# First stage of a hybrid encoder block on 8 cores: norm vector, first key block, row tiles and function table handled otherwise

### Which function is being tuned?

```python
h = rmsnorm(x, attn_norm_g[l])                      # x: (4, 4096, 2048) float32
z = h @ w_in[l]
c_q, c_kv, k_rope, gate_b, gate_c, sc_h = jnp.split(z, split_points, axis=-1)
...
kv = (rmsnorm(c_kv, kv_a_norm_g[l]) @ w_kv_b[l]).reshape(b, s, MLA_HEADS, QK_NOPE_DIM + V_HEAD_DIM)
k_pe = apply_rope(k_rope[:, :, None, :], cos, sin)
...   # attention, gated short convolution, output projection, ConvFFN, final norm
```

### Which lines change?

The norm vector is loaded as one row, spread over the partitions by four matmuls with a column of ones and copied from PSUM to `gbc`. The first key block of 512 is cut into two of 256, with up to four units behind a tail in that stretch. The row tiles use three buffers, the third in the room of the first part of `wq4`, which therefore loads in two parts, the last 7 of its 16 slices after tile 10 has arrived, the first 9 after tile 29 has been scaled. The `wkv` loads wait for tile 0 and not for tile 1. The next rope table is issued right behind the evacuation of unit r, no longer behind the head of the third tile of a block. ScalarE runs one square root on constants ahead of everything.

```diff
@@ -79,19 +79,28 @@
 SPAIR, OBANK, MISC = (0, 2), (4, 5), (6, 7)
 NXT = 33
 
+KBLOCKS = [(0, 256), (256, 256)] + [(512 * i, 512) for i in range(1, 8)]
+NKB = len(KBLOCKS)
+
+XBUF = [i % 3 for i in range(30)] + [0, 1, 0]
+
 
 def kv_plan(turns):
 
 
-    steps = [("head", 0, None), ("head", 1, None)]
+    steps = [("gain", None, [turns.take(ALL) for _ in range(4)]), ("head", 0, None), ("head", 1, None)]
     todo, pending = [], []
+    last_tile = {(c0 + n) // 128 - 1: b for b, (c0, n) in enumerate(KBLOCKS)}
 
     def pump(n):
         for u in pending:
             steps.append(("evac",) + u)
+            if u[0][1] == "r" and u[0][0] + 1 < NKB:
+                steps.append(("table", u[0][0] + 1, None))
         pending.clear()
         for _ in range(n):
-            if todo:
+
+            if todo and (todo[0][0], {"n": 3, "d": "r"}.get(todo[0][1])) not in [p for p, _ in pending]:
                 kb, u = todo.pop(0)
                 f = turns.take(ALL)
                 steps.append(("unit", (kb, u), f))
@@ -101,10 +110,15 @@
         if i + 2 < NXT:
             steps.append(("head", i + 2, None))
         steps.append(("tail", i, [turns.take(ALL) for _ in range(4)]))
-        pump(2)
-
-        if i % 4 == 3:
-            todo.extend((i // 4, u) for u in ("r", 0, 1, 2, 3, "d", "n"))
+
+        if i < 4:
+            if i in last_tile:
+                todo.extend((last_tile[i], u) for u in ("r", 0, 1, 2, 3, "d", "n"))
+            pump(4)
+        else:
+            pump(4 if i < 6 else 2)
+            if i in last_tile:
+                todo.extend((last_tile[i], u) for u in ("r", 0, 1, 2, 3, "d", "n"))
     while todo or pending:
         pump(1)
     return steps
@@ -253,6 +267,7 @@
     fin = sb("fin", [128, 3, 8], F32)
     edge = sb("edge", [128, KC, 2], BF16)
     junk = sb("junk", [128, 512], BF16)
+    ones_row = sb("ones_row", [1, 128], F32)
 
     aA = place[0] = (place[0] + 31) // 32 * 32
     aA2 = aA + 32768
@@ -276,14 +291,18 @@
     rstdb = sb("rstdb", [128, 512], F32)
     ktb = sb("ktb", [128, 512], F32)
     kt = sb("kt", [128, 512], F32)
-    assert place[0] <= aB
+    assert place[0] <= aB - 1024
+    place[0] = aA2
+    xt2 = sb("xt2", [128, D], F32)
+    grow = sb("grow", [1, D], F32)
+    assert place[0] <= aA3
     place[0] = aB
     wkv = sb("wkv", [128, 5, KC, 128], BF16)
     hsk = [sb("hsk%d" % i, [128, D], BF16) for i in range(3)]
     assert place[0] <= aC
     place[0] = aC
     kropeT = sb("kropeT", [128, SEQ], BF16)
-    xt = [sb("xt%d" % i, [128, D], F32) for i in range(2)]
+    xt = [sb("xt%d" % i, [128, D], F32) for i in range(2)] + [xt2]
     place[0] = aC2
     ckvf = sb("ckvf", [128, 4, 512], F32)
     place[0] = aC3
@@ -398,15 +417,17 @@
     const_set = signal("const_set")
     twin_in = signal("twin_in", 16)
     gbc_in = signal("gbc_in", 16)
+    grow_in = signal("grow_in", 16)
+    gbc_done = signal("gbc_done")
     msk_in = signal("msk_in", 16)
     sq_done = signal("sq_done")
     rs_done = signal("rs_done")
     rc_done = signal("rc_done")
     hs_done = signal("hs_done")
     dve_step = signal("dve_step")
-    x_in = ring("x_in", 2)
+    x_in = ring("x_in", 3)
     wkv_in = ring("wkv_in", 5)
-    wq4_in = signal("wq4_in", 16)
+    wq4_in = ring("wq4_in", 2)
     ktb_in = signal("ktb_in", 16)
     sqb_done = signal("sqb_done")
     kv_scaled = signal("kv_scaled")
@@ -493,6 +514,10 @@
         c = kv_cols(i // 4) + 128 * (i % 4)
         return slice(c, c + 128)
 
+    def block_cols(b):
+        c = kv_cols(KBLOCKS[b][0] // 512) + KBLOCKS[b][0] % 512
+        return slice(c, c + KBLOCKS[b][1])
+
     def tile_rows(i):
         return 4 if i == NXT - 1 else 128
 
@@ -541,40 +566,49 @@
             t.then_inc(filled[f.bank], 1)
 
     def pe_kv(pe):
-        pe.wait_ge(const_set.sem, const_set.at("ident_bf"))
         for what, ix, f in plan_kv:
-            if what == "tail":
+            if what == "gain":
+                pe.wait_ge(const_set.sem, const_set.at("ones_row"))
+                pe.wait_ge(grow_in.sem, grow_in.at())
+                for q in range(4):
+                    mm = pe.matmul(ps[f[q].bank][:, :], ones_row[0:1, :], grow[0:1, 512 * q:512 * q + 512],
+                                   start=True, stop=True)
+                    mm.then_inc(filled[f[q].bank], 1)
+            elif what == "tail":
+                if ix == 0:
+                    pe.wait_ge(const_set.sem, const_set.at("ident_bf"))
                 pe_transposes(pe, "kv", ix, tile_rows(ix), hsk[ix % 3], f)
             elif what == "unit":
                 kb, u = ix
+                k0, n = KBLOCKS[kb]
                 if u == "r":
                     pe.wait_ge(wkv_in[4].sem, wkv_in[4].at())
-                    for g in kv_tails[4 * kb + 3][1::2]:
+                    for g in kv_tails[(k0 + n) // 128 - 1][1::2]:
                         pe.wait_ge(emptied[g.bank], g.turn)
                 pe_wait_bank(pe, f)
                 if u == "n":
                     for m in range(4):
                         pe.wait_ge(sqb_done.sem, sqb_done.at(kb, m))
-                        mm = pe.matmul(ps[f.bank][:, :], ones_bf[:, :], sqb[:, m, :], start=m == 0, stop=m == 3)
+                        mm = pe.matmul(ps[f.bank][:, 0:n], ones_bf[:, :], sqb[:, m, 0:n], start=m == 0, stop=m == 3)
                 elif u == "d":
                     r = kv_units[kb, "r"]
                     pe.wait_ge(emptied[r.bank], r.turn)
                     pe.wait_ge(twin_in.sem, twin_in.at())
-                    mm = pe.matmul(ps[f.bank][:, :], twin[:, :], kt[:, :], start=True, stop=True)
+                    mm = pe.matmul(ps[f.bank][:, 0:n], twin[:, :], kt[:, 0:n], start=True, stop=True)
                 else:
                     if kb == 0 and u != "r":
                         pe.wait_ge(wkv_in[u].sem, wkv_in[u].at())
                     c0 = 512 if u == "r" else u * 128
-                    h0 = kv_cols(kb)
                     for k in range(KC):
-                        mm = pe.matmul(ps[f.bank][:, :], wkv[:, c0 // 128, k, :], hT[:, k, h0:h0 + 512],
+                        mm = pe.matmul(ps[f.bank][:, 0:n], wkv[:, c0 // 128, k, :], hT[:, k, block_cols(kb)],
                                        start=k == 0, stop=k == KC - 1)
                 mm.then_inc(filled[f.bank], 1)
 
     def pe_in(pe):
         for g in kv_tails[31][1::2] + kv_tails[32][1::2]:
             pe.wait_ge(emptied[g.bank], g.turn)
-        pe.wait_ge(wq4_in.sem, wq4_in.at())
+        for i in range(2):
+            pe.wait_ge(wq4_in[i].sem, wq4_in[i].at())
         n = 0
         for what, ix, f in plan_in:
             if what == "q":
@@ -801,14 +835,17 @@
 
     def ring_free(kb):
 
-        return kv_units[{2: 0, 3: 1, 6: 2, 7: 3}[kb], 3] if kb in (2, 3, 6, 7) else None
+        return kv_units[{2: 1, 3: 2, 6: 3, 7: 4}[kb], 3] if kb in (2, 3, 6, 7) else None
 
     def act_kv(act):
+
+        act.wait_ge(const_set.sem, const_set.at("ones_f"))
+        act.activation(fin[:, 0, 0:1], ones_f[:, :], AF.Sqrt)
         for what, ix, f in plan_kv:
             if what == "head":
-                act.wait_ge(x_in[ix % 2].sem, x_in[ix % 2].at(ix))
+                act.wait_ge(x_in[XBUF[ix]].sem, x_in[XBUF[ix]].at(ix))
                 rows = tile_rows(ix)
-                act_norm(act, "kv", ix, xt[ix % 2][:rows, :], rows, hsk[ix % 3], kv_tails[ix - 3][3] if ix >= 3 else None)
+                act_norm(act, "kv", ix, xt[XBUF[ix]][:rows, :], rows, hsk[ix % 3], kv_tails[ix - 3][3] if ix >= 3 else None)
             elif what == "tail":
                 kb, t = ix // 4, ix % 4
                 if t == 0 and ring_free(kb):
@@ -820,23 +857,24 @@
                         emptied[f[q].bank], 1)
             elif what == "evac":
                 kb, u = ix
+                k0, n = KBLOCKS[kb]
                 if u == "n":
                     act.wait_ge(filled[f.bank], f.turn)
                     if kb:
                         act.wait_ge(kv_recip.sem, kv_recip.at(kb - 1))
-                    act.activation(rsb[:, :], ps[f.bank][:, :], AF.Sqrt, scale=1.0 / 512, bias=EPS).then_inc(
+                    act.activation(rsb[:, 0:n], ps[f.bank][:, 0:n], AF.Sqrt, scale=1.0 / 512, bias=EPS).then_inc(
                         emptied[f.bank], 1)
                 elif u == "d":
                     act.wait_ge(filled[f.bank], f.turn)
-                    act.copy(kropeT[:, kb * 512:(kb + 1) * 512], ps[f.bank][:, :]).then_inc(emptied[f.bank], 1)
+                    act.copy(kropeT[:, k0:k0 + n], ps[f.bank][:, 0:n]).then_inc(emptied[f.bank], 1)
                 elif u != "r":
                     act.wait_ge(filled[f.bank], f.turn)
                     if kb:
                         act.wait_ge(kv_scaled.sem, kv_scaled.at(kb - 1, u))
                         g = kv_units[kb - 1, "n"]
                         act.wait_ge(filled[g.bank], g.turn)
-                    act.activation(sqb[:, u, :], ps[f.bank][:, :], AF.Square).then_inc(sqb_done.up(kb, u), 1)
```

(72 more changed lines are left out.)

### What did one profiled run look like?

The page is one execution under the profiler, slowest core; times in us unless marked ns, Lnnn a source line. Parts: engine busy times, 40 slices in busy tenths (PEclk is TensorE's granted clock), DMA queues, the critical chain, the costliest instruction groups (busy, mean ns, idle before and its releaser), DMA issues.

```text
span 3692.3 us, 64289 instructions; the slowest of 8 cores (3684.4 to 3692.3 us)
## 1 busy us (share of the span) xinstructions
PE 3590.4 (97%) x25406; PEld 2208.3 (60%) x25406; DVE 1261.8 (34%) x1610; ACT 1384.4 (37%) x2144; POOL 310.1 (8%) x248
## 2 busy tenths in 40 slices
PE   5899999999999999999999999999999999999998
PEld 2445555677777777744466666654446666665444
DVE  4663434323222222156533333320004433332003
ACT  4652000466666666722244444420114444442001
POOL 0000000000000000000012222210002222121000
PEclk9999999999999999999999999999999999999999
DMA  8423322100000000746634644357655754334644
GB/s 206 160 90 63 57 47 46 30 2 2 2 2 2 2 2 2 132 123 164 177 69 81 103 78 78 71 115 158 133 128 147 179 101 81 75 75 81 143 79 123
DMA packets 89826, 314.42 MB, mean 85 GB/s; under 512 B 39864, under 2 KB 40248, under 8 KB 62392
## 3 DMA queue, kind: packets, MB, share of 16 engines
q0 software_dynamic: 22464, 168.31, 25.9%
q1 hardware_dynamic: 67072, 142.00, 12.7%
HBM read 428.24 MB, written 50.34 MB: 130 GB/s over the span
## 4 chain that ended last, share of the span: by engine, by line
PE 93%; DMA 3%; DVE 2%; ACT 1%; issue 1%; DVEq 0%; SPq 0%; ACTq 0%; POOLq 0%
PE psall L745 33%; PE psall L773 16%; PE psall L603 9%; PE psall L683 7%; PE psall L660 6%; PE psall L662 6%; PE psall L719 3%; PE psall L724 3%; DMA xt<-xall 2%; PE psall L570 2%; PE psall L585 2%; PE psall L633 1%; PE psall L625 1%; PE psall L619 1%; ACT hsk L795 1%
## 5 line engine op out<-in xcount | busy, mean ns | idle before, releaser
L745 PE MATMUL psall<-h2T,wu 128*128 128x342 bf16 x8448 | 1232.5, 308 | 5.3 <-DVE h2T L1226 4.4
L745 PEld LDWEIGHTS psall<-h2T,wu 128*128 128x128 bf16 x8448 | 818.3, 97 | 419.6 <-issue 6.0
L896 ACT ACTIVATE PT<-psall 128x768 bf16<-128x768 f32 (+1 forms) x768 | 568.4, 741 | 311.2 <-PE psall L662 303.1
L773 PE MATMUL psall<-wdn,actT 128*128 128x512 bf16 x2816 | 608.1, 379 | 0.0
L773 PEld LDWEIGHTS psall<-wdn,actT 128*128 128x128 bf16 x2816 | 275.5, 98 | 332.0
L660 PE MATMUL psall<-QhN,KhT 128*128 128x384 bf16 (+1 forms) x1536 | 460.9, 309 | 1.6 <-ACT PT L896 1.4
L662 PE MATMUL psall<-QhR,kropeT 128*128 128x384 bf16 (+1 forms) x1536 | 461.2, 309 | 0.0
L1235 DVE SCALAR_TENSOR_TENSOR tg<-ug,ctab,tg 128x1024 f32<-128x1024 f32 x88 | 113.0, 1284 | 766.5 <-ACT tg L964 766.5
L683 PE MATMUL psall<-Vh,PT 128*128 128x129 bf16 x4352 | 374.0, 220 | 0.1
L683 PEld LDWEIGHTS psall<-Vh,PT 128*128 128x128 bf16 x4352 | 306.5, 98 | 83.4 <-issue 0.9
L603 PE MATMUL psall<-hT,win 128*128 128x410 bf16 (+1 forms) x1920 | 334.1, 336 | 0.0
(11 more groups left out here) (144 smaller groups left out, 2574.6 us busy)
## 6 DMA issues: line engine op xcount, KB each, us to landing
wu<-w_up POOLq DMA_DIRECT2D x88, 1024.0 KB, 8.9
wdn<-w_dn POOLq DMA_DIRECT2D x32, 1408.0 KB, 13.4
xt<-xall SPq DMA_DIRECT2D x32, 1024.0 KB, 6.2
xo<-xall SPq DMA_DIRECT2D x16, 1024.0 KB, 10.7
x_kept<-xo SPq DMA_DIRECT2D x16, 1024.0 KB, 11.3
win<-w_chb POOLq DMA_DIRECT2D x24, 512.0 KB, 5.5
wo<-w_o POOLq DMA_DIRECT2D x4, 2048.0 KB, 39.9
xb<-x_kept SPq DMA_DIRECT2D x32, 256.0 KB, 6.9
```

Of the source, the lines that this page charges most:

```text
L745: mm = pe.matmul(ps[fl.bank][:, 0:n], wu[wi][:, half, k, :], h2T[:, k, c0:c0 + n], start=k == 0, stop=k == KC - 1)
L773: mm = pe.matmul(ps[fl.bank][:, :], actT[:, c, t * 128:(t + 1) * 128], wdn_at(p, fb * NQ + q)[:, i, :], start=c == 0, stop=c == NUP - 1)
L896: act.activation(PT[slot][:, :, 0:n], psall[:, a:a + 2, 0:n], AF.Exp, scale=SCALE).then_inc(exp_done.up(m), 1)
```

### How fast was the old version?

| | |
|---|---|
| time, median of 3 runs | 3693.42 us (3693.26 to 3697.13) |
| the profiled execution's own time | 3693.86 us |
| its span, slowest core | 3692.3 us (cores 3684.4 to 3692.3) |
| granted TensorE clock, mean of each core | 0.992 to 0.994 |
| PE busy | 3590.4 us (97%) |
| DVE, ACT, POOL busy | 34%, 37%, 8% |
| first matmul of the next stage (L585) begins | 268.64 us |
| PE busy in 0 to 20, 20 to 40, 40 to 60, 60 to 80, 80 to 100 us | 1.87, 5.01, 8.43, 19.05, 14.46 us |
| PE busy in 100 to 150, 150 to 200, 200 to 250 us | 41.82, 45.68, 45.54 us |
| moved by the DMA in 0 to 270 us | 42.05 MB, mean 156 GB/s |

### What was expected?

The prediction took a nearly idle TensorE behind full queues to bound the first 55 us, then the plan's order at 27.5 us per block. 30 us won minus 3 lost gave 27 us less: 3666 us, range 3644 to 3684 us.

### Did it help?

The kernel now needs 0.82% more time.

| | before | after |
|---|---|---|
| time, median | 3693.42 us (3693.26 to 3697.13, 3 runs; 3695.28 us with a fourth of 3794.9 us) | 3724.44 us (3722.79 to 3726.71, 4 runs) |
| ratio after to before | | 1.0082, 95% interval 1.0066 to 1.0098 |
| span of the profiled execution | 3692.3 us | 3722.2 us (cores 3715.0 to 3722.2) |
| granted TensorE clock, by core | 0.992 to 0.994 | 0.987 to 0.988 |
| next stage begins, slowest core | 268.5 us | 299.7 us |

The kernel became about 30 us slower, and all of it is in the stage that was changed: on the slowest core the span grew by 29.9 us and the stage by 31.2 us. Lines of the kernel after are 33 to 57 further down (L570 became L603, L1056 L1103, L1404 L1459, L585 L619).

The account below looks back on a forecast made before the run.

Parts of the forecast that it names:

- a block may stay at 27 to 28 us ... a loss of about 3 us in all: Later key blocks of the first stage: with the table moved ahead, the third buffer drains once per block, losing about 3 us.
- TensorE begins on two tiles, kt of the block of tiles 4 to 7 at about 70 us, the rest of the stage 30 us ahead: Start of the first stage: TensorE begins at about 25 to 30 us, that kt stands at 70 not 100 us.
- I expect no gain from three buffers there: Later key blocks of the first stage: the third row buffer drains once in each block, so it gains nothing.
- the later stages are untouched: Stages after the changed one: no gain or loss, so the sum is 30 minus 3, 27 us less.
- the 15.82 us wait for a row tile with wq4 in flight: First stage, at 78.74 us in the kernel before: this 15.82 us wait for a tile mostly goes.
- the strongest way to the other side: Six later blocks grow to 33 us by the drained buffer, 33 us lost against 30 won: 3696 us; slower by over 0.2%: 0.03.
- the 30 us of gain: First stage: kt of the block of tiles 4 to 7 at about 70 us, not 100, puts the rest 30 us ahead.

### Why was the prediction wrong?

The forecast was 3666 us, 27 us faster; measured were 3724.44 us, 0.8% slower. The main cause is the new place of the rope table's load in SyncE's queue: moved alone in the kernel before, it cost some 40 us. Two marks are used below: kt, VectorE's product of the rope unit with the rope table, which comes once in each key block, and the end of the first stage, taken as the first matmul of the next one (median of the cores). A tile's head is its load, its norm on ScalarE and its scaling on VectorE; its tail is its 16 transposes on TensorE and their copies; a unit is one of the seven pieces of TensorE's work on a key block.

- **The step that failed: "a block may stay at 27 to 28 us ... a loss of about 3 us in all".** The load of the next row tile sits behind the rope table's in SyncE's queue, and the table must wait until kt has been made from the single buffer. That moving the table ahead by one tile would drain the row buffers was seen; its size was not. This is the main cause of the slowdown. Moved alone in the kernel before, the table's new place took the time from about 3696 to 3736.5 us (ratio 1.0101, interval 1.0078 to 1.0124) and the stage's end from 262.9 to 304.3 us. With the wait taken out of the changed kernel by a second table buffer, the stage ended at 247.8 instead of 294.7 us. In the changed kernel the later blocks took 32.0 us from kt to kt in place of 27.5 (slowest core; by the median of the cores 31.3 and 26.8), and before the later blocks began there were two more such stops, with row tile loads of 7.85 and 7.86 us on the chain of waits at 44.54 and 71.93 us.
- **Why it was mis-sized.** I priced the wait as one load hidden behind work already queued. The trace of the kernel before shows a tile's load just as close behind kt, but for a tile that ScalarE needs only after other work: it waited 0.59 to 4.62 us for it in five blocks. For the tile one earlier in the order ScalarE stood 7.86 to 10.57 us in each of five blocks (in one of them 9.02 us, until 211.53 us), because it does nothing behind that tile's head, not even copy transposes that had been ready for 5 us. In the Trainium skill, TensorE: Matmul & The Clock Gate, "Architectural detail: the array is 16× 32×32, not 1× 128×128", ScalarE's and VectorE's queues are called strict FIFO; by that rule, the trace agrees: the copy at 213.74 us had stood ready since 208.84 us behind the wait.
- **The second step that failed: TensorE begins on two tiles, kt of the block of tiles 4 to 7 at about 70 us, the rest of the stage 30 us ahead.** The early beginning came about (first unit at 32.00 in place of 54.02 us; 25 to 30 had been forecast), but kt of that block came at 108.46 us, later than the 100.39 us before. By the median of the cores the stage grew by 31.8 us: 6.0 us stood at this kt, the rest came in the six blocks behind it. Without the table's wait (second table buffer) it still came at 95.7 us. With the first block whole again as well it came at 84.5 us, although TensorE began at 45.00 us. Two half blocks and four units behind a tail thus cost 13.4 us of the stage together (247.8 against 234.4 us) instead of winning it; which of the two costs what was not separated. In the trace with them ScalarE waits 7 us twice for the next tail, and TensorE's granted clock in 40 to 100 us is 0.83 instead of 1.00. An early start of the engine that bounds was taken for an early end.
- **"I expect no gain from three buffers there", in the later blocks: nearly right, but the gain at the start had no term.** With two row buffers, and nothing else different from the changed kernel with a second table buffer, a later block took 24.5 us in place of 24.0. But the stage ended 8.5 us later: 6.3 us stood already at the first kt, 9.0 us at that of tiles 4 to 7.
- **Right:** the later stages are untouched (the span grew by 29.9 us, the stage by 31.2 us), the 15.82 us wait for a row tile with wq4 in flight went (one of 6.93 us stood there once the table's wait was out), and the mechanism named as the strongest way to the other side, 5.5 us more in each of six blocks and 3696 us, was the one that acted. It had been given little chance: 0.03 for slower by over 0.2%. The later blocks took 4.5 us more each; the time ended beyond 3696 us because the 30 us of gain that were set against them did not come.

Without the two harmful parts the time comes out at the forecast 3666 us, but by coincidence: the parts of the gain are not those of the forecast. The norm vector spread on chip, three row buffers, earlier weights, the split wq4 and the early function table, with a second rope table buffer and a whole first block, took 3666.69 and 3668.70 us (ratio 0.9932, interval 0.9908 to 0.9956). Against the kernel before with a second table buffer the stage ends 19.1 us sooner (234.4 against 253.5 us); of that the third buffer is the only part that was measured (8.5 us, in the kernel with half blocks), and the shares of the others stay open.

### What carries over to other kernels?

When a load moves in the queue of the engine that issues it, ask what it waits for, which load now stands behind it, and which engine needs that one first: one place in the order turned waits of 0.6 to 4.6 us into waits of 7.9 to 10.6 us, block after block. A buffer of 2 KB per partition that takes such a wait out was worth 46.9 us of the stage in the changed kernel, and 9.4 us in the kernel before. And starting the bounding engine sooner on smaller pieces gained nothing here, where the pieces stood in front of the work that feeds it; compare the time at which a later, full block is reached, not the time of the first matmul.

### What did the runs show of the hardware?

- **The granted clock fell where TensorE stopped again and again.** In the changed kernel TensorE was busy for 8.12, 13.58 and 9.04 us of the 20 us stretches from 40 to 100 us, and was granted 0.79, 0.84 and 0.50, the last being the 1.2 GHz level throughout. The busy time of a stretch alone does not tell the clock: 20 to 40 us had 8.00 us of work at 1.00, and what sets the clock in each stretch was not separated. The first 32 matmuls of 512 columns at full load then took 9.85 us, against 6.91 us at full clock, 2.9 us more on top of the stops themselves. The Trainium skill, TensorE: Matmul & The Clock Gate, "Wait — 56ns, not 53.3ns?", states 426.7 ns for such a matmul cold and 215.7 ns warm; the trace agrees with both: between 97.54 and 102.66 us, still at the lower clock, the weight loads of these matmuls stand 427 ns apart (5.12 us / 12), and 6.91 us / 32 = 216 ns. The 9.85 us hold some matmuls of either kind. With the whole first block and a second table buffer every stretch up to 250 us was granted 1.00.
- **An earlier stage end is not all kept.** With the whole first block and two table buffers the stage ended 28.5 us sooner than before (median core), and the time fell by about 25 us. One place where some of it goes: TensorE's wait for the attention's query weights (`wq<-w_qb`) was 0.9 to 4.3 us by core, where the kernel before had at most 1.8 us. Why that load lands later relative to the work was not tried.
